# First quarter of the expert table U as split products, with their low parts made by GpSimd

### What does this kernel compute?

```python
def peer_block(h, w_q, sub_keys, u_tab, v_tab):
    q = (h @ w_q).reshape(T, PEER_HEADS, 2, D_HALF)
    s = jnp.einsum('thpe,pke->thpk', q, sub_keys)          # 128 keys
    s1, i1 = lax.top_k(s[:, :, 0], PEER_TOPK)              # top 16 of each half
    s2, i2 = lax.top_k(s[:, :, 1], PEER_TOPK)
    cand = (s1[..., :, None] + s2[..., None, :]).reshape(T, PEER_HEADS, 256)
    top_s, top_c = lax.top_k(cand, PEER_TOPK)
    expert = i1[top_c // 16] * N_KEYS + i2[top_c % 16]     # 16384 experts
    g = jax.nn.softmax(top_s, axis=-1)
    a = jnp.einsum('td,thkd->thk', h, u_tab[expert])
    coef = g * jax.nn.gelu(a)
    return jnp.einsum('thk,thkd->td', coef, v_tab[expert])
```

### Which lines change?

The first quarter of U is computed as split products too. GpSimd makes its 32 low parts per layer (`first_low`) before it begins the gathers of that layer; VectorE goes on making the others. `h_hi` and `h_lo` are made chunk by chunk during the queries and not beside the routing. So that they have their place by then, the queries `qT` and the scores `S2` and `Ssam` move to the space of C. ScalarE makes `w_hi` from three halves ahead of the quarter on, the slot transposes come one half before its end and not two, and the PSUM bank of a half moves by one.

```diff
--- before.py
+++ after.py
@@ -107,7 +107,11 @@
 HBLK = BLK // 2
 HI_SLOTS = 4
 HI_LEAD, LO_LEAD = 3, 2
-SPLIT = 7 * EQ
+SPLIT = NQ * 2 * EQ
+LATER = SPLIT - EQ
+
+
+POOL_LOWS = 0
 
 NROW = SH * TOP
 STAGE_BUFS = 2
@@ -120,7 +124,7 @@
 TURN_AFTER = 25
 SAMPLES_AT = 6 * EQ + 28
 
-SLOTS_EARLY = 2
+SLOTS_EARLY = 1
 
 GATE_LAG = 7
 
@@ -287,9 +291,9 @@
         masks = view(big, 4736, NSAMP)
         iota = view(big, 15872, P)
 
-        qT = view(wide, 0, HP, T)
-        S2 = view(mid, 0, 2, HP * NK)
-        Ssam = view(mid, 2 * HP * NK, 2 * SH, NK)
+        qT = view(big, 0, HP, T)
+        S2 = [view(big, at, HP * NK) for at in (EQ * TD, 2 * EQ * TD - HP * NK)]
+        Ssam = view(big, EQ * TD + HP * NK, 2 * SH, NK)
         cand = view(big, EQ * T + 2048, PH, NCAND)
 
         eq = big[:, EQ * T + 4096:EQ * T + 5120].bitcast(F16)
@@ -384,6 +388,7 @@
         root_made, root_turned, cols_ready = sem("root_made"), sem("root_turned"), sem("cols_ready")
         hi_made, lo_made = sem("hi_made"), sem("lo_made")
         halves_begun = sem("halves_begun")
+        first_lo_made = sem("first_lo_made")
 
         ehi_made, elo_made, ehalves_begun = sem("ehi_made"), sem("elo_made"), sem("ehalves_begun")
         eh_hi_made, eh_lo_made = sem("eh_hi_made"), sem("eh_lo_made")
@@ -563,8 +568,16 @@
                     pool.wait_ge(rows_added, layer * NROW + k - ADD_BUFS + 1)
                 pool.dma_start(add_bufs[k % ADD_BUFS], staged_rows[layer, k]).then_inc(rows_back[k % ADD_BUFS], 16)
 
+            def first_low(layer, n):
+
+                pool.wait_ge(hi_made, layer * SPLIT + EQ + n + 1)
+                pool.tensor_tensor(w_lo[:, n % (2 * R), :], ring[:, n // 2 % R, n % 2 * HBLK:(n % 2 + 1) * HBLK],
+                                   w_hi[:, n % HI_SLOTS, :], ALU.subtract).then_inc(first_lo_made, 1)
+
             def peer_moves(layer):
 
+                for n in range(-EQ, POOL_LOWS):
+                    first_low(layer, n)
                 pool.wait_ge(rows_known, layer + 1)
                 gather(layer, 0, NROW * DC)
                 stage_row(layer, NROW - 1)
@@ -847,25 +860,6 @@
                                               hot2[:, j % RH, c, t // 2, :, t % 2], start=(c == 0), stop=(c == GATE_PARTS - 1))
                         g.then_inc(gate_full, 1)
 
-                def up_whole(q):
-
-                    n0 = state["block"]
-                    k0 = A0[f"U{layer}"] + q * EQ
-                    pe.wait_ge(act_free, A0[f"U{layer}"])
-                    for j in range(EQ):
-                        r = arrived(n0 + j // 2)
-                        if j == EQ - SLOTS_EARLY:
-                            slot_transposes()
-                        pe.wait_ge(act_free, k0 + j - 3)
-                        for c in range(DC):
-                            at = ((j % 2) * DC + c) * P
-                            last = pe.matmul(ps[:, j % 4, 0:T], ring[:, r, at:at + P], hT[:, c, :],
-                                             start=(c == 0), stop=(c == DC - 1))
-                            if c == 0 and j % 2 == 0:
-                                last.then_inc(blocks_begun, 1)
-                        last.then_inc(act_full, 1)
-                    state["block"] += EQ // 2
-
                 def product(out, h, tile, hi, lo, start, stop):
 
                     at = slice(tile * P, (tile + 1) * P)
@@ -877,20 +871,44 @@
                         two.then_inc(halves_begun, 1)
                     return pe.matmul(out, w_lo[:, h % (2 * R), at], hi, start=False, stop=stop)
 
+                def first_lows(n):
+
+                    pe.wait_ge(first_lo_made, layer * (EQ + POOL_LOWS) + n + 1)
+
+                def up_first():
+
+                    k0 = A0[f"U{layer}"]
+                    for h in range(EQ):
+                        if h == EQ - SLOTS_EARLY:
+                            slot_transposes()
+                        first_lows(h)
+                        pe.wait_ge(act_free, k0 + h - 3)
+                        for c in range(DC):
+                            if h == 0:
+                                pe.wait_ge(h_lo_made, layer * DC + c + 1)
+                            last = product(ps[:, (h + 1) % 4, 0:T], h, c, h_hi[:, c, :], h_lo[:, c, :],
+                                           c == 0, c == DC - 1)
+                        last.then_inc(act_full, 1)
+                    state["block"] += EQ // 2
+
+                def up_row(q, gates, h, it):
+
+                    k0 = A0[f"U{layer}"] + q * EQ
+                    pe.wait_ge(act_free, it * 16 + (k0 + h - 3))
+                    for c in range(DC):
+                        last = product(ps[:, (h + 1) % 4, 0:T], h, c, h_hi[:, c, :], h_lo[:, c, :],
+                                       c == 0, c == DC - 1)
+                        if c == DC - 1:
+                            last.then_inc(act_full, 1)
+                        gate_groups(gates, h * DC + c, 16 * DC, it)
+
                 def up(q, gates=None):
 
                     h0 = state["half"]
-                    k0 = A0[f"U{layer}"] + q * EQ
                     with pe.Fori(0, 2) as it:
                         for h in range(16):
                             pe.wait_ge(lo_made, it * 16 + (h0 + h + 1))
-                            pe.wait_ge(act_free, it * 16 + (k0 + h - 3))
-                            for c in range(DC):
-                                last = product(ps[:, h % 4, 0:T], h, c, h_hi[:, c, :], h_lo[:, c, :],
-                                               c == 0, c == DC - 1)
-                                if c == DC - 1:
-                                    last.then_inc(act_full, 1)
-                                gate_groups(gates, h * DC + c, 16 * DC, it)
+                            up_row(q, gates, h, it)
                     state["half"] += EQ
                     state["block"] += EQ // 2
 
@@ -932,10 +950,8 @@
                     state["half"] += EQ
                     state["block"] += EQ // 2
 
-                pe.wait_ge(h_ready, (1 + 2 * layer) * DC + DC)
-                up_whole(0)
+                up_first()
                 pe.wait_ge(dve_free, D0[f"V{layer}"])
-                pe.wait_ge(h_lo_made, layer + 1)
                 up(1, FIRST)
                 down(0)
                 up(2, LAST_UP)
@@ -1177,7 +1193,7 @@
 
         early_block = [0, 8, 8 + 8, 8 + 8 + DC, 8 + 8 + DC + 8 + 8 * EQ // 2 + 12]
         first_split_block = [8 + 8 + DC + 8 + EQ // 2]
-        first_split_block.append(first_split_block[0] + SPLIT // 2 + 3 + 3 + 3 + 3 + 8 + EQ // 2)
+        first_split_block.append(first_split_block[0] + LATER // 2 + 3 + 3 + 3 + 3 + 8 + EQ // 2)
 
 
         @block.scalar
@@ -1284,14 +1300,21 @@
                     if DC - HI_LEAD <= c:
                         early_upper(e0, c - (DC - HI_LEAD))
                 norm_part(2 + 2 * layer, e0)
+                def upper_h(c):
+                    act.wait_ge(h_ready, (1 + 2 * layer) * DC + c + 1)
+                    act.activation(h_hi[:, c, :], hT[:, c, :], ACT.Copy).then_inc(h_hi_made, 1)
+
                 for k in range(HI_LEAD + 1, 16):
                     early_upper(e0, k)
+                    if k >= 16 - DC + 1:
+                        upper_h(k - (16 - DC + 1))
+                upper_h(DC - 1)
 
                 block0 = first_split_block[layer]
 
                 def upper_part(k, it=None, per=16):
 
-                    n = layer * SPLIT + k
+                    n = layer * SPLIT + EQ + k
                     bl = block0 + k // 2
                     want = 16 * (bl // R + 1)
                     act.wait_ge(landed[bl % R], want if it is None else it * (2 * per) + want)
@@ -1364,10 +1387,10 @@
                         upper_part(k0 + h, it, 8)
                         act.wait_ge(act_full, u0 + h + 1 if it is None else it * 8 + (u0 + h + 1))
                         e = h if it is None else it * 8 + h
-                        act.activation(C[:, q % 2, e, :], ps[:, h % 4, 0:TD], ACT.Gelu_apprx_tanh)
+                        act.activation(C[:, q % 2, e, :], ps[:, (h + 1) % 4, 0:TD], ACT.Gelu_apprx_tanh)
                         if it is None and h == 0:
                             acts_free(q)
-                        act.activation(csam[:, e, :], ps[:, h % 4, TD:T], ACT.Gelu_apprx_tanh).then_inc(act_free, 1)
+                        act.activation(csam[:, e, :], ps[:, (h + 1) % 4, TD:T], ACT.Gelu_apprx_tanh).then_inc(act_free, 1)
 
                     if split is not None:
                         gates_applied(split)
@@ -1419,7 +1442,7 @@
                         return
                     for k in range(8):
                         upper_part(k0 + k)
-                    left = min(EQ, SPLIT - k0)
+                    left = min(EQ, LATER - k0)
                     if nth == 5:
 
                         with act.Fori(1, EQ // 8 - 1) as it:
@@ -1431,7 +1454,7 @@
                             if at:
                                 if h == 29:
```

(32 more changed lines are left out.)

### What did one profiled run look like?

One profiled execution on the slowest core, in us unless ns is written; L12 is line 12 of the kernel. 1 busy time (PEld: TensorE's weight loads), 2 busy tenths in 40 slices (PEclk: granted clock), 3 DMA queues, 4 the chain that ended last, 5 costly groups with the idle time before them and its releaser, 6 DMA issues.

```text
span 2206.6 us, 42240 instructions
## 1 busy us (share of the span) xinstructions
PE 2157.0 (98%) x16989; PEld 2019.3 (92%) x16989; DVE 1450.4 (66%) x2914; ACT 907.3 (41%) x1520; POOL 814.5 (37%) x796
## 2 busy tenths in 40 slices
PE   8989999999999999999999999999999999999996
PEld 5889977999999999999987688789999999999996
DVE  6565696896586665468732267949857765635885
ACT  5534311454364435434323242125534543543432
POOL 1000067787776000170242003778767820004310
PEclk9999999999999999999999999999999999999998
DMA  6424366778878775587985144677798777557882
GB/s 224 161 96 169 123 208 218 247 241 307 297 266 280 244 282 171 192 296 281 345 262 171 57 151 141 216 238 234 260 326 272 276 269 277 201 171 241 328 315 92
DMA packets 113268, 504.40 MB, mean 229 GB/s; under 512 B 21537, under 2 KB 21537, under 8 KB 73665
## 3 DMA queue, kind: packets, MB, share of 16 engines
q1 hardware_dynamic: 59760, 350.54, 45.9%
q0 software_dynamic: 42992, 122.49, 16.6%
q10 hardware_dynamic: 10368, 29.36, 3.8%
HBM read 435.14 MB, written 67.17 MB: 228 GB/s over the span
## 4 chain that ended last, share of the span: by engine, by line
PE 87%; POOL 4%; DVE 3%; ACT 2%; DMA 2%; issue 2%; SPq 0%; ACTq 0%; DVEq 0%
PE ps L872 18%; PE ps L873 18%; PE ps L878 18%; PE ps L862 11%; POOL coef L556 4%; PE ps L846 3%; PE ps L1101 1%; PE ps L712 1%; PE ps L714 1%; PE ps L713 1%; PE ps L1023 1%; PE ps L999 1%; DMA sample_acts<-big 1%; PE ps L757 1%; PE ps L809 1%
## 5 line engine op out<-in xcount | busy, mean ns | idle before, releaser
L1886 DVE TENSOR_TENSOR w_lo<-ring,w_hi 128x1024 fp32r<-128x1024 f32 x448 | 545.0, 1221 | 253.2 <-ACT w_hi L1301 237.0
L1301 ACT ACTIVATE w_hi<-ring 128x1024 fp32r<-128x1024 f32 x448 | 474.5, 1060 | 422.0 <-PE ps L873 388.3
L873 PE MATMUL ps<-C_lo,w_hi 128*128 128x256 f32 x2048 | 584.1, 285 | 0.0
L872 PE MATMUL ps<-C_hi,w_hi 128*128 128x256 f32 x2048 | 573.3, 280 | 6.0 <-DVE w_lo L1886 4.1
L878 PE MATMUL ps<-C_hi,w_lo 128*128 128x256 f32 x2048 | 573.1, 280 | 0.0
L872 PE MATMUL ps<-h_hi,w_hi 128*128 128x288 f32 x1536 | 463.1, 302 | 0.0
L873 PE MATMUL ps<-h_lo,w_hi 128*128 128x288 f32 x1536 | 453.0, 295 | 0.0
L878 PE MATMUL ps<-h_hi,w_lo 128*128 128x288 f32 x1536 | 451.6, 294 | 0.0
L546 POOL DMA_INDIRECT acc<-in_V,row_of x256 | 294.6, 1151 | 398.4 <-DVE row_of L1855 297.5
L872 PEld LDWEIGHTS ps<-C_hi,w_hi 128*128 128x128 f32 x2048 | 385.8, 188 | 7.2 <-DVE w_lo L1886 4.5
L873 PEld LDWEIGHTS ps<-C_lo,w_hi 128*128 128x128 f32 x2048 | 385.8, 188 | 0.0
(11 more groups left out here) (296 smaller groups left out, 2892.0 us busy)
## 6 DMA issues: line engine op xcount, KB each, us to landing
ring<-in_U SPq DMA_DIRECT2D x128, 1024.0 KB
ring<-in_V SPq DMA_DIRECT2D x128, 1024.0 KB
mid<-kept_gates SPq DMA_DIRECT2D x96, 256.0 KB, 5.6
ring<-in_peer_q SPq DMA_DIRECT2D x16, 1024.0 KB
staged_rows<-acc POOLq DMA_DIRECT2D x32, 512.0 KB, 5.2
staged_rows<-big POOLq DMA_DIRECT2D x32, 512.0 KB
kept_gates<-mid ACTq DMA_DIRECT2D x32, 512.0 KB
big<-staged_rows POOLq DMA_DIRECT2D x22, 512.0 KB, 7.0
```

What stands on the lines that cost most here:

```text
L872: one = pe.matmul(out, w_hi[:, h % HI_SLOTS, at], hi, start=start, stop=False)
L873: two = pe.matmul(out, w_hi[:, h % HI_SLOTS, at], lo, start=False, stop=False)
L1301: act.activation(w_hi[:, k % HI_SLOTS, :], ring[:, bl % R, (k % 2) * HBLK:(k % 2 + 1) * HBLK], ACT.Copy).then_inc(hi_made, 1)
L1886: dve.tensor_tensor(w_lo[:, n % (2 * R), :], ring[:, n // 2 % R, n % 2 * HBLK:(n % 2 + 1) * HBLK], w_hi[:, n % HI_SLOTS, :], ALU.subtract) ...
```

### How long did it take before?

| | |
|---|---|
| median of 3 runs | 2212.32 us (2209.59 to 2212.98) |
| profiled execution | 2208.45 us, span 2206.6 us |
| TensorE (PE) matmul busy | 2157.0 us, 98% |
| TensorE weight load (PEld) busy | 2019.3 us, 92% |
| VectorE (DVE) busy | 1450.4 us, 66% |
| ScalarE (ACT) busy | 907.3 us, 41% |
| GpSimd (POOL) busy | 814.5 us, 37% |
| chain that ended last, by engine | PE 87%, POOL 4%, DVE 3%, ACT 2%, DMA 2%, issue 2% |
| DMA | 504.40 MB, mean 229 GB/s |
| granted TensorE clock, mean | 0.994 |

### Faster or slower?

The kernel now needs 1.3% more time.

The kernel after takes 2241.25 us (median of 4 runs, 2237.36 to 2242.72) against 2211.64 us before. The ratio is 1.0132, with a 95% interval of 1.0114 to 1.015, so it is slower by 29.6 us. The profiled execution took 2239.96 us, its span is 2238.1 us.

What follows compares the result with a forecast made beforehand. TensorE was taken to set the time where the change acts. 44 us saved less two pauses of about 8 us gave 28 us, so 2185 us was predicted, range 2165 to 2228 us.

Steps and rivals of the forecast that it cites:

- What a split product saves: First quarter of U on TensorE: 0.400 us per product in place of 0.486, 22 us less per layer, 44 in all.
- GpSimd's speed: First quarter of U: each GpSimd subtraction estimated at 2 to 3 us, under the 3.2 us of a half.
- What the two engines cost each other: Routing beside GpSimd's subtractions: VectorE's two-input operations stretch, 10 to 15 us more routing, a 5 to 10 us pause.
- its way to the other side: Routing: whole instructions exclude each other, some 60 wait up to 2 us or more, routing about 150 us, kernel about 2260.
- The slack: End of routing before TensorE wants its slots: about 6 us, less a few for the exponent and the weights.
- The clock after a pause: TensorE's clock after a pause before the slot transposes: the prediction has no term for it.
- The late gathers: Row gathers behind GpSimd's 32 subtractions: begin some 95 us later, with idle time behind them, so nothing counted.

### Why was the prediction wrong?

The main cause of the 29.6 us: while one of GpSimd's 64 subtractions (2.40 us each) runs, a VectorE instruction of the routing that begins beside it and has two inputs in SBUF, or now and then a single one, makes no progress until the subtraction has ended. Such a hold costs 2.1 us, and 19 of them make the routing of a layer 40.6 us longer, so that TensorE, 31 halves into the quarter, waits 35.4 us per layer for the slots. With the 64 subtractions left out, and TensorE's matmuls on the low parts of that quarter reading the high parts at the same cost, the kernel took 2163.85 us: the subtractions cost 77.4 us and turn a gain of 47.7 us into a loss.

**What a split product saves (right).** The prediction took 0.486 us for a whole product and 0.400 for a split one, 22 us less per layer and 44 in all. Without the subtractions the first layer's quarter lasts 103.1 us from its start to that of the next (271.37 to 374.48) against 124.7 before (272.22 to 396.90), and the kernel gains 47.7 us. The step held. TensorE's idle time behind it is what changed the sum.

**GpSimd's speed (right).** Two to three us were estimated for a subtraction, under the 3.2 us of a half, and it takes 2.40. GpSimd keeps pace; the trace has no wait of TensorE for a low part of the first quarter. The Trainium skill, in "GPSIMD Engine Reference", section 3.1, gives 4497 ns for such an operation with 2048 elements, which halved would be an estimate of 2.25 us; the trace is near that, with 2.40.

**What the two engines cost each other (the step that failed).** The prediction allowed 10 to 15 us more routing per layer and a pause of about 8. Measured, against the kernel with the subtractions left out: the routing of a layer lasts 40.6 us longer (139.0 in place of 98.5), and TensorE pauses for 35.4 us. The 10 to 15 us would about double the two groups of two-input operations that the prediction looked at (12.9 us), as if an operation slowed down by its own length. But what a hold costs follows the length of the GpSimd instruction: a 128x32 operation of 0.19 us took 2.34 us. Between the two kernels that differ in the subtractions alone, the tensor-tensor operations of the first layer's routing grew from 24.7 to 56.6 us, the tensor-scalar ones by 6.4 us and the scalar-tensor-tensor ones by 2.3. The same GpSimd work in pieces of 128x256, 0.74 us each, cost 20.2 us of pause in place of 35.4, and 2208.72 us in all, though GpSimd was busy 37 us longer. That whole instructions exclude each other, and not single elements, is shown by this and by the ends in the timeline.

The prediction had this exclusion as its way to the other side, with 2260 us and a chance of 0.24 for slower, and put its range's upper end at 2228. The mechanism of that branch was right and its size too high: it let each of some 60 two-input operations wait, and the routing last about 150 us. But a subtraction holds at most one operation, and 29 of them run beside a layer's routing. Of its 58 two-input operations 16 were held, and 3 tensor-scalar ones, and it lasted 139.0 us. The branch deserved more weight than an overlap without a price. The Trainium skill has the conflict, in "GPSIMD Engine Reference", section 1: the SBUF interfaces are shared with VectorE, with contention where VectorE's instruction has two SBUF inputs or a two-port mode. The traces agree for two inputs: each of the 16 two-input operations of the first layer's routing that began beside a subtraction was held, and the searches for maxima (MAX8, FIND_INDEX8, MATCH_REPLACE8 and their loads), of which some 150 began beside one, kept their lengths within 0.3 us in sum. Three tensor-scalar operations, with one tensor input, were held too; no trace shows in which mode they ran.

**The slack (right).** The prediction counted about 6 us between the end of the routing and TensorE's need for the slots, less a few for the exponent and the weights behind the routing. Without the subtractions TensorE came to its transposes 99.3 us into the quarter and the routing had ended 92.0 us in; where nothing else is in the way, the steps from there to the gates take 2.2 us (405.13 to 407.36 in the kernel after). That leaves 5.0 us. The pauses say the same: 40.6 us of longer routing became 35.4 of pause, and with a copy in place of the subtraction 8.5 us became 3.35.

**The clock after a pause (left out).** The prediction put this at nothing. A pause costs more than itself. Granted TensorE clock in the kernel after, in stretches of the first layer (us, length, PE busy, clock, DMA share, GB/s); TensorE stands from 372.0 to 407.4:

```profile
372.00:376.00 4.00, 0.00 (x0) 0.88 0.56 209
376.00:380.00 4.00, 0.00 (x0) 0.50 0.20 49
...
408.00:410.00 2.00, 2.00 (x11) 0.50 0.15 33
410.00:412.00 2.00, 2.00 (x10) 0.50 0.12 33
412.00:414.00 2.00, 2.00 (x15) 0.85 0.24 66
```

The clock is at full (2.4 GHz) until TensorE stops, falls in the pause and is at half (1.2 GHz) from 376 us on. When TensorE returns it runs at half speed for about 5 us. Its transposes behind the pause, and the same ones without the subtractions:

```profile
407.42 1.54 PE L832 MATMUL ps<-ident,work 128*128 128x128 f32 x6 [35.42 <-DVE row_gate L1901]
...
370.63 0.82 PE L831 MATMUL ps<-ident,work 128*128 128x128 f32 x6
```

From the first transpose to the start of the next quarter, with the last half of this one in between, TensorE takes 6.2 us (407.42 to 413.66) where it takes 3.9 without the pause (370.63 to 374.48). That is 2.4 us per layer.

**The sum, redone.** Per layer: 21.6 us saved (103.1 against 124.7), 35.4 of pause and 2.4 of slow clock, together 16.2 us slower, 32.4 us for two layers. Measured were 29.6. In the profiled executions the stretch between the two quarters is 3.6 us shorter in the kernel after than before; no run shows why.

**The late gathers (right).** They began 85 us later, behind the 32 subtractions (366.5 in place of 281.6 us), and nothing was counted for that. The kernel without the subtractions had them nearly as late, at 362.9 us, and gained 47.7 us, more than TensorE's sum of 44.

### What carries over to other kernels?

Work given to GpSimd beside a busy VectorE is not priced by GpSimd's own time. Count VectorE's instructions with two SBUF inputs (and the tensor-scalar ones) in that stretch, and charge each that can meet a GpSimd instruction with nearly that instruction's whole length, but not more holds than there are GpSimd instructions: here 19 holds of 2.1 us for 29 subtractions of 2.4 us. Then see how much slack VectorE's chain has; here 5 us of slack stood against 40.6 us. Shorter GpSimd instructions lower the price: four pieces in place of one gave back 32.5 of 77.4 us.

### What the hardware did that was not expected

- Beside GpSimd subtractions of 2.40 us a VectorE instruction of 0.19 us took 2.34 us, and one of 1.23 us took 3.30.
- The two engines do not always take turns. With the subtractions in pieces of 0.74 us, one VectorE addition of 0.69 us took 3.48 us in the first layer and ended 0.56 us after the fifth piece in a row. Why this one and not the other 48 that were held is open.
- Not only two-input instructions are held. A 128x32 tensor-scalar on VectorE (0.24 us) took 2.36 us beside the subtractions, and with the subtractions in pieces a 128x32 cast of 0.18 us took 0.65.
- A GpSimd copy with one input, 1.04 us long, holds VectorE too, for 0.7 to 0.9 us.
- The gather issues of GpSimd did not hold the routing. In the kernel before they filled two thirds of GpSimd's time beside it (13.7 of 20 us), and its 128x2048 operations took 1234 ns there, and 1225 ns with GpSimd idle. GpSimd being busy is not what hurts.
- A pause of TensorE as short as 3.35 us was followed by half clock: in the kernel with the copy the transposes behind it took 1.54 us as well.
